# Differential attention: two softmax denominators in one PSUM bank, and no copy of them in SBUF

## The chip, the cores and the metric

One Trainium2 chip, 8 cores. Every core runs the same program on one of the eight batch rows; nothing is exchanged between cores. The metric is the device time of the slowest core in microseconds, lower is better. Engines are TensorE (PE, its weight loads PEld), VectorE (DVE), ScalarE (ACT), GpSimd (POOL) and SyncE (SP).

## The reference

One encoder layer: a token mixer (differential attention of 4 heads beside chunked attention of 8 heads), then cross-attention into 256 memory tokens, then a squared-ReLU MLP, each with a residual and a layer norm. The change lies in the differential attention. Each head has two query/key pairs of dimension 64 and one value of dimension 128; both softmaxes run over all key chunks of 64 up to the query's own chunk:

```python
s = jnp.einsum('bqhtd,bkhtd->bthqk', qb, k).astype(jnp.float32)
allowed = k_chunk[None, :] <= qc[:, None]
p = jax.nn.softmax(jnp.where(allowed, s, NEG_INF), axis=-1)
a = p[:, 0] - lam * p[:, 1]
return jnp.einsum('bhqk,bkhe->bqhe', a.astype(v.dtype), v)
...
return rms_norm(o, subln_g) * (1.0 - lambda_init)
```

The sequence has 2048 tokens, in 16 key tiles of 128 and 4 query blocks of 512.

## The kernel before

The program records its operations in one order for all engines; each engine runs its own in that order, and waits are put in where a tile (in SBUF or a PSUM bank) is read or written by another engine. So the order of the calls in the loop at lines 671 to 693 is the order on every engine. The stages follow one another: projections and rotary, differential attention, chunked attention, output projection with layer norm, cross-attention, MLP.

Scores are held transposed, keys on the partitions. For a head h and a query block G, `diff_qk_burst` (L595) computes one key tile's scores for the two softmaxes t = 0, 1: two matmuls that contract over 64 rows, on the two halves of the array's rows, into two neighbouring banks (4 and 5 or 6 and 7, in turn). `diff_exps` (L606) turns them into probabilities in bf16: one activation of 128x1024 for a tile below the diagonal, two smaller ones (64 columns masked by a bias, then the rest) on the diagonal, where the columns shrink to 512, 384, 256 and 128. `diff_av_burst` (L620) then runs four matmuls: for each t the values into bank t, and a 128x128 block of ones, `ones_bf`, into bank 2+t. The ones make every partition of bank 2+t the sum over the keys, that is the softmax's denominator, already spread over all 128 partitions.

The loop runs one key tile ahead with the scores: scores of tile kt+1, activations of tile kt, burst of tile kt. A group (h, G) has 4G+4 key tiles. At its end `diff_epilogue1` (L635) takes the logarithm of the two denominator banks to the SBUF tiles `fs[0]`, `fs[1]` on ScalarE and copies the two value banks to SBUF on VectorE. The rest is put off into the next group: after that group's first activations comes `diff_epilogue2a` (L645), with two exponentials of the negated logarithms, two multiplies by them, the combination with lambda, and the square; after its third tile (G = 0) or its fourth comes `diff_epilogue2b` (L659), with the sum of squares as one matmul with ones into a score bank, two activations for the inverse root, and the result. The last group's two parts stand at lines 692 and 693. The chunked attention that follows uses banks 0 to 7 in a similar loop. `mm` with `skip=True` (a matmul that adds to an open group) is line 274 in the profile, other matmuls 277, `act` without a bias 284, with one 286, `tt` 296, `vcopy` 293, `stt` 305.

Of the kernel before, what the change touches and what calls it, by code (L numbers as in the profile page):

```python
# [13 lines left out]
AF = mybir.ActivationFunctionType  # L14
ALU = mybir.AluOpType
# [218 lines left out]
def build_program(stop_after=99, debug=()):  # L234
# [25 lines left out]
    with ExitStack() as st:  # L260
        AR = st.enter_context(nc.sbuf_tensor("arena", [128, ARENA_BYTES // 4], F32))
        PSALL = st.enter_context(nc.psum_tensor("psall", [128, 8 * 512], F32))
        PS = [PSALL[:, i * 512:(i + 1) * 512] for i in range(8)]
# [3 lines left out]
        RPS = [Res(f"ps{i}") for i in range(8)]  # L267
# [4 lines left out]
        def mm(out, lhsT, rhs, start, stop, reads, writes, skip=False):  # L272
            if skip:
                S.op("pe", lambda e: e.matmul(out, lhsT, rhs, start=start, stop=stop, skip_group_check=True),  # L274
                     reads=reads, writes=writes)
            else:
                S.op("pe", lambda e: e.matmul(out, lhsT, rhs, start=start, stop=stop), reads=reads, writes=writes)  # L277
# [4 lines left out]
        def act(out, in_, func, reads, writes, scale=1.0, bias=None):  # L282
            if bias is None:
                S.op("act", lambda e: e.activation(out, in_, func, scale=scale), reads=reads, writes=writes)  # L284
            else:
                S.op("act", lambda e: e.activation(out, in_, func, bias=bias, scale=scale),  # L286
                     reads=reads, writes=writes)
# [4 lines left out]
        def vcopy(out, in_, reads, writes):  # L292
            S.op("dve", lambda e: e.tensor_copy(out, in_), reads=reads, writes=writes)  # L293

        def tt(out, in0, in1, op, reads, writes):
            S.op("dve", lambda e: e.tensor_tensor(out, in0, in1, op), reads=reads, writes=writes)  # L296
# [7 lines left out]
        def stt(out, in0, scalar, in1, op0, op1, reads, writes):  # L304
            S.op("dve", lambda e: e.scalar_tensor_tensor(out, in0, scalar, in1, op0, op1),  # L305
                 reads=reads, writes=writes)
# [18 lines left out]
        ones_bf, r_ob = A.bf16(128, 1, "onesb")  # L325
# [106 lines left out]
        V = v_flat.rearrange("p (t n) -> p t n", t=NT)  # L432
# [117 lines left out]
        if stop_after >= 2:  # L550
# [39 lines left out]
            fs = []  # L590
# [4 lines left out]
            def diff_qk_burst(h, G, kt):  # L595
                q0 = G * 512
                r = kt - 4 * G
                a = 0 if r < 0 else 128 * r
                bs = (4 + 2 * (kt % 2), 5 + 2 * (kt % 2))
                for t in range(2):  # L600
                    rows = slice(t * 64, (t + 1) * 64)
                    mm(PS[bs[t]][:, a:512], QKT[rows, 4 + h, kt * 128:(kt + 1) * 128],
                       QKT[rows, h, q0 + a:q0 + 512], True, True, reads=[r_qkt[4 + h], r_qkt[h]],
                       writes=[RPS[bs[0]], RPS[bs[1]]] if t == 0 else [RPS[bs[1]]])

            def diff_exps(h, G, kt):  # L606
                r = kt - 4 * G
                sl = kt % 2
                pp = pspair(4 + 2 * sl)
                pt2, rpt = ptp[sl]  # L610
                wr = [RPS[4 + 2 * sl], RPS[5 + 2 * sl], rpt]
                if r < 0:
                    act(pt2, pp, AF.Exp, [], wr, scale=0.125)
                    return
                a = 128 * r
                act(pt2[:, :, a:a + 64], pp[:, :, a:a + 64], AF.Exp, [R_CF], wr, scale=0.125, bias=maskb)
                if a + 64 < 512:
                    act(pt2[:, :, a + 64:512], pp[:, :, a + 64:512], AF.Exp, [], wr, scale=0.125)

            def diff_av_burst(h, G, kt, first):  # L620
                r = kt - 4 * G
                a = 0 if r < 0 else 128 * r
                rp = [pts[2 * (kt % 2)][1], pts[2 * (kt % 2) + 1][1]]
                n = 0
                for t in range(2):
                    pt, rpt = pts[2 * (kt % 2) + t]
                    for (bank, lhs) in ((t, V[:, kt, h * 128:(h + 1) * 128]), (2 + t, ones_bf)):
                        st_ = first[bank]
                        first[bank] = False
                        mm(PS[bank][:, a:512], lhs, pt[:, a:512], st_, False,  # L630
                           reads=(rp if n == 0 else [rpt]) + [r_v[kt], R_OB],
                           writes=[RPS[0], RPS[1], RPS[2], RPS[3]] if n == 0 else [RPS[bank]], skip=True)
                        n += 1

            def diff_epilogue1(h, G, par):  # L635
                lz0, rlz0 = fs[0]
                lz1, rlz1 = fs[1]
                o0, ro0 = fs[2 + 4 * par]
                o1, ro1 = fs[3]
                act(lz0, PS[2][:], AF.Ln, [], [RPS[2], rlz0])  # L640
                act(lz1, PS[3][:], AF.Ln, [], [RPS[3], rlz1])
                vcopy(o0, PS[0][:], [], [RPS[0], ro0])
                vcopy(o1, PS[1][:], [], [RPS[1], ro1])

            def diff_epilogue2a(h, G, par):  # L645
                lz0, rlz0 = fs[0]
                lz1, rlz1 = fs[1]
                o0, ro0 = fs[2 + 4 * par]
                o1, ro1 = fs[3]
                osq, rosq = fs[4]  # L650
                osq_b = osq.bitcast(BF16)[:, 0:512]
                act(lz0, lz0, AF.Exp, [], [rlz0], scale=-1.0)
                act(lz1, lz1, AF.Exp, [], [rlz1], scale=-1.0)
                tt(o0, o0, lz0, ALU.mult, [rlz0], [ro0])
                tt(o1, o1, lz1, ALU.mult, [rlz1], [ro1])
                stt(o0, o1, neglam, o0, ALU.mult, ALU.add, [ro1, R_SM], [ro0])
                tt(osq_b, o0, o0, ALU.mult, [ro0], [rosq])

            def diff_epilogue2b(h, G, par, bk):  # L659
                q0 = G * 512  # L660
                rs_, rrs_ = fs[5]
                o0, ro0 = fs[2 + 4 * par]
                osq, rosq = fs[4]
                osq_b = osq.bitcast(BF16)[:, 0:512]
                mm(PS[bk][:], ones_bf, osq_b, True, True, reads=[rosq, R_OB], writes=[RPS[bk]])
                act(rs_, PS[bk][:], AF.Ln, [R_CF], [RPS[bk], rrs_], scale=1.0 / 128.0, bias=epsc)
                act(rs_, rs_, AF.Exp, [], [rrs_], scale=-0.5)
                stt(ACTT[:, h, q0:q0 + 512], o0, gcol, rs_, ALU.mult, ALU.mult, [ro0, rrs_, R_G],
                    r_actt[G * 4:(G + 1) * 4])

            deferred = None
            dcount = 0
            for h in range(4):
                for G in range(NG):
                    first = {0: True, 1: True, 2: True, 3: True}
                    nkt = 4 * G + 4
                    diff_qk_burst(h, G, 0)
                    for kt in range(nkt):
                        if kt + 1 < nkt:
                            diff_qk_burst(h, G, kt + 1)  # L680
                        diff_exps(h, G, kt)
                        if deferred is not None:
                            if kt == 0:
                                diff_epilogue2a(*deferred)
                            if kt == (2 if nkt == 4 else 3):
                                diff_epilogue2b(*deferred, 4 + 2 * (kt % 2))
                                deferred = None
                        diff_av_burst(h, G, kt, first)
                    diff_epilogue1(h, G, dcount % 2)
                    deferred = (h, G, dcount % 2)  # L690
                    dcount += 1
            diff_epilogue2a(*deferred)
            diff_epilogue2b(*deferred, 6)

            def chunk_geom(G, kt):
# [56 lines left out]
            for hp in range(4):  # L752
                for G in range(NG):
                    kts = list(range(max(0, 4 * G - 4), 4 * G + 4))
                    first = [True, True]
                    n = len(kts)
# [376 lines left out]
```

How the kernel before makes its waits and increments, by code:

```python
            def body(eng, ops=ops):  # L166
                for o in ops:
                    for (s, v) in waits[o]:
                        eng.wait_ge(s, v)
                    ins = o.fn(eng)
                    if o.sig:
                        ins.then_inc(o.sem, 16 if o.dma else 1)
```

## Time and profile before

| | us |
|---|---|
| median of 3 runs | 1532.37 |
| lowest and highest of them | 1530.37, 1612.53 |
| the profiled execution, its own time | 1530.69 |
| span of its slowest core (core 0), first to last instruction | 1529.2 |
| spans of the other cores | 1517.5 to 1526.9 |

The profile is of one execution. Times in a timeline count from the start of the span. A matmul's end is modelled, so rows tell of matmuls by their starts; a row of a timeline that ends in xN stands for N like instructions, and gives their first start and the time to the last end. In brackets is the time for which the engine was idle before the row, and what ended it. PEclk is the TensorE clock that was granted, as a share of 2.4 GHz; it has two levels, 1.2 and 2.4 GHz.

### The profile page before, as it was taken

The page shows a single profiled execution, that of the slowest core. Times are in us where ns is not written, and L with a number is a line of the kernel's source. Part 1 is how long each engine was busy: PE and PEld are TensorE (multiplying, and loading weights), DVE is VectorE, ACT ScalarE, POOL GpSimd, SP SyncE. Part 2 cuts the span into 40 slices and gives each one's busy share as a digit, 9 for nine tenths or more (in the row PEclk, how much of TensorE's full clock was granted, in tenths as well). Part 3 has the DMA queues.
Part 4 walks back from the last instruction along what each step waited for, and adds up shares of the span by engine and source line. Part 5 has one row for each costly group of instructions (what it writes and reads, how often), then busy time and mean ns, then how long its engine had stood idle before and what let it go on. Part 6 is the DMA issues. An engine that isn't in the chain of part 4 may idle for free.

```text
span 1529.2 us, 18181 instructions; the slowest of 8 cores (1517.5 to 1529.2 us)
## 1 busy us (share of the span) xinstructions
PE 1186.4 (78%) x5587; PEld 501.1 (33%) x5696; DVE 748.4 (49%) x1162; ACT 683.5 (45%) x1133; POOL 170.0 (11%) x109
## 2 busy tenths in 40 slices
PE   2689993777777756569647989649999999999971
PEld 1344431222222211113223534224444444444420
DVE  7600385232223144443861235864565565466685
ACT  1333321777777777772681162782102211201343
POOL 1100000000000000000460000450000000000158
PEclk9899996988898976768988999989999999999975
DMA  9423112000000000004403380103113132131023
GB/s 139 69 42 56 29 28 59 1 1 1 1 1 1 1 1 1 1 1 145 105 27 69 50 117 1 28 6 78 29 31 53 28 50 35 28 56 28 14 83 124
DMA packets 41917, 61.66 MB, mean 40 GB/s; under 512 B 2144, under 2 KB 28000, under 8 KB 41824
## 3 DMA queue, kind: packets, MB, share of 16 engines
q0 software_dynamic: 31760, 38.28, 16.4%
q1 hardware_dynamic: 10064, 22.23, 4.4%
q8 instruction: 48, 0.79, 0.2%
q14 instruction: 45, 0.37, 0.1%
HBM read 90.39 MB, written 8.39 MB: 65 GB/s over the span
## 4 chain that ended last, share of the span: by engine, by line
PE 61%; DVE 12%; ACT 11%; issue 9%; DMA 5%; POOL 1%; DVEq 0%; ACTq 0%; POOLq 0%; SPq 0%
PE psall L277 50%; PE psall L274 11%; ACT arena L284 7%; DVE arena L296 5%; ACT arena L290 2%; ACT arena L286 2%; DVE arena L797 2%; DVE arena L798 2%; DMA arena<-x 1%; DVE arena L305 1%; DMA arena<-w_in 1%; DMA arena<-w_mv 1%; POOL arena L821 1%; DVE psall L296 1%; DMA arena<-mem 1%
## 5 line engine op out<-in xcount | busy, mean ns | idle before, releaser
L277 PE MATMUL psall<-arena 128*128 128x512 bf16 (+3 forms) x4348 | 956.2, 383 | 70.6 <-DVE arena L296 28.9
L277 PEld LDWEIGHTS psall<-arena 128*128 128x128 bf16 (+1 forms) x4432 | 405.3, 99 | 633.3 <-issue 210.1
L284 ACT ACTIVATE arena<-psall 128x512 f32<-128x512 f32 (+7 forms) x512 | 342.3, 688 | 407.8 <-PE psall L277 361.5
L274 PE MATMUL psall<-arena 128*128 128x512 bf16 (+3 forms) x839 | 222.1, 382 | 139.4 <-ACT arena L284 78.7
L296 DVE TENSOR_TENSOR arena<-arena 128x512 bf16<-128x512 f32 (+2 forms) x266 | 210.1, 795 | 179.2 <-ACT arena L284 159.4
L296 DVE TENSOR_TENSOR arena<-arena,psall 128x512 f32<-128x512 f32 x224 | 153.3, 687 | 33.4 <-PE psall L277 28.8
L290 ACT CAST arena<-psall 128x512 bf16<-128x512 f32 (+1 forms) x118 | 68.1, 578 | 209.4 <-PE psall L277 209.4
L274 PEld LDWEIGHTS psall<-arena 128*128 128x128 bf16 x864 | 68.7, 102 | 243.7 <-issue 212.8
L821 POOL TENSOR_TENSOR arena<-arena 128x1024 f32<-128x1024 f32 x48 | 114.3, 2383 | 145.2 <-DVE arena L296 144.0
L286 ACT ACTIVATE arena<-arena 128x1 f32<-128x1 f32 x96 | 73.6, 767 | 106.8 <-DVE arena L300 102.4
L296 DVE TENSOR_TENSOR arena<-psall,arena 128x512 f32<-128x512 f32 (+2 forms) x128 | 85.1, 687 | 67.5 <-ACT arena L284 52.1
L280 PE MATMUL psall<-arena 128*128 128x128 bf16 x400 | 36.5, 246 | 100.3 <-ACT arena L290 72.4
L284 ACT ACTIVATE arena<-arena 128x1 f32<-128x1 f32 (+3 forms) x196 | 86.8, 453 | 14.9 <-ACT arena L284 0.2
L293 DVE COPY arena<-psall 128x512 f32<-128x512 f32 (+1 forms) x33 | 21.3, 687 | 135.6 <-PE psall L274 119.3
L305 DVE SCALAR_TENSOR_TENSOR arena<-arena,psall 128x512 f32<-128x512 f32 x96 | 65.7, 685 | 40.0 <-PE psall L277 32.7
L300 DVE TENSOR_SCALAR arena<-arena 128x1 f32<-128x1 f32 (+3 forms) x79 | 21.9, 277 | 120.5 <-ACT arena L284 104.8
L305 DVE SCALAR_TENSOR_TENSOR arena<-arena 128x512 f32<-128x512 f32 (+2 forms) x53 | 38.3, 722 | 62.4 <-ACT arena L284 58.5
L280 PEld LDWEIGHTS psall<-arena 128*128 128x128 bf16 x400 | 29.2, 110 | 118.1 <-issue 115.5
L296 DVE TENSOR_TENSOR psall<-psall,arena 128x512 f32<-128x512 f32 (+1 forms) x76 | 44.8, 599 | 44.0 <-PE psall L277 44.0
L286 ACT ACTIVATE arena<-psall,arena 128x128 bf16<-128x128 f32 (+1 forms) x128 | 51.9, 405 | 30.4 <-PE psall L277 25.7
L315 POOL DMA_DIRECT2D arena<-w_mq x2 | 1.7, 873 | 521.2 <-PE psall L277 521.2
L290 ACT COPY arena<-psall 128x1024 bf16<-128x1024 bf16 x49 | 49.1, 1002 | 23.4 <-PE psall L280 23.4
(26 smaller groups left out, 204.8 us busy)
## 6 DMA issues: line engine op xcount, KB each, us to landing
arena<-x SPq DMA_DIRECT2D x32, 256.0 KB, 3.0
arena<-w_up POOLq DMA_DIRECT2D x8, 1024.0 KB, 8.6
arena<-w_down POOLq DMA_DIRECT2D x8, 1024.0 KB, 8.1
out<-arena SPq DMA_DIRECT2D x16, 512.0 KB, 2.6
arena<-w_in POOLq DMA_DIRECT2D x6, 1024.0 KB, 11.5
arena<-x POOLq DMA_DIRECT2D x16, 256.0 KB, 3.9
arena<-lnp SPq DMA_DIRECT2D x3, 1024.0 KB, 7.1
arena<-w_o POOLq DMA_DIRECT2D x2, 1024.0 KB, 8.8
```

The source lines that it names most:

```text
L274: S.op("pe", lambda e: e.matmul(out, lhsT, rhs, start=start, stop=stop, skip_group_check=True), reads=reads, writes=writes)
L277: S.op("pe", lambda e: e.matmul(out, lhsT, rhs, start=start, stop=stop), reads=reads, writes=writes)
L280: S.op("pe", lambda e: e.transpose(out, in_, ident), reads=reads, writes=writes)
L284: S.op("act", lambda e: e.activation(out, in_, func, scale=scale), reads=reads, writes=writes)
L286: S.op("act", lambda e: e.activation(out, in_, func, bias=bias, scale=scale), reads=reads, writes=writes)
L290: S.op("act", lambda e: e.copy(out, in_), reads=reads, writes=writes)
L296: S.op("dve", lambda e: e.tensor_tensor(out, in0, in1, op), reads=reads, writes=writes)
L300: S.op("dve", lambda e: e.tensor_scalar(out, in0, s1, None, op0), reads=reads, writes=writes)
L305: S.op("dve", lambda e: e.scalar_tensor_tensor(out, in0, scalar, in1, op0, op1), reads=reads, writes=writes)
L797: S.op("dve", lambda e: e.bn_stats(st6[:, 0, :], xt[:, 0:512]), reads=[r_x[t]], writes=[rs])
L798: S.op("dve", lambda e: e.bn_stats(st6[:, 1, :], xt[:, 512:1024]), reads=[r_x[t]], writes=[rs])
L821: S.op("pool", lambda e: e.tensor_tensor(xt, xt, GB[:, 1, :], ALU.add), reads=[R_GB], writes=[r_x[t]])
```

## The change

The ones-matmuls use 64 of the 128 columns of ones. The denominator of t = 0 goes to partitions 0 to 63 and that of t = 1 to partitions 64 to 127 of one bank, `zb`, which is 2 and 3 in turn from group to group. One Ln and one Exp then cover both denominators, in place in that bank; `fs[0]` and `fs[1]` are no longer used here. The multiplies read the bank, and since each denominator now stands on 64 partitions only, each of the two multiplies becomes two of 64 partitions. The bank is held until they are done; the next group works in the other one. The first matmul of a burst is recorded as a writer of banks 0, 1 and zb.

```diff
-                    for (bank, lhs) in ((t, V[:, kt, h * 128:(h + 1) * 128]), (2 + t, ones_bf)):
-                        st_ = first[bank]
-                        first[bank] = False
-                        mm(PS[bank][:, a:512], lhs, pt[:, a:512], st_, False,
+                    for (key, out, lhs) in ((t, PS[t][:, a:512], V[:, kt, h * 128:(h + 1) * 128]),
+                                            (2 + t, PS[zb][t * 64:(t + 1) * 64, a:512], ones_bf[:, 0:64])):
+                        st_ = first[key]
+                        first[key] = False
+                        mm(out, lhs, pt[:, a:512], st_, False,
...
-                act(lz0, PS[2][:], AF.Ln, [], [RPS[2], rlz0])
-                act(lz1, PS[3][:], AF.Ln, [], [RPS[3], rlz1])
+                act(PS[zb][:], PS[zb][:], AF.Ln, [], [RPS[zb]])
...
-                act(lz0, lz0, AF.Exp, [], [rlz0], scale=-1.0)
-                act(lz1, lz1, AF.Exp, [], [rlz1], scale=-1.0)
-                tt(o0, o0, lz0, ALU.mult, [rlz0], [ro0])
-                tt(o1, o1, lz1, ALU.mult, [rlz1], [ro1])
+                act(PS[zb][:], PS[zb][:], AF.Exp, [], [RPS[zb]], scale=-1.0)
+                for (o_, ro_, zl) in ((o0, ro0, 0), (o1, ro1, 64)):
+                    for pl in (0, 64):
+                        tt(o_[pl:pl + 64, :], o_[pl:pl + 64, :], PS[zb][zl:zl + 64, :], ALU.mult,
+                           [], [RPS[zb], ro_])
...
+                    zb = 2 + dcount % 2
```

On TensorE, in the full-width steps of a group, L277 is the score pair and L274 the burst. Before:

```order
L277 MATMUL psall<-arena 128x512 x2
L274 MATMUL psall<-arena 128x512 x4
L277 MATMUL psall<-arena 128x512 x2
L274 MATMUL psall<-arena 128x512 x4
L277 MATMUL psall<-arena 128x512 x3
```

And now:

```order
L277 MATMUL psall<-arena 128x512 x2
L274 MATMUL psall<-arena 128x512
L274 MATMUL psall<-arena 64x512
L274 MATMUL psall<-arena 128x512
L274 MATMUL psall<-arena 64x512
L277 MATMUL psall<-arena 128x512 x2
```

The burst of four equal matmuls has become full, half, full, half; nothing has changed places.

On ScalarE, around the start of a group (L286 and the first L284 of a pair are a diagonal tile, 128x1024 a full-width tile):

```order
-L284 ACTIVATE arena<-psall 128x512 x2
-L284 ACTIVATE arena<-psall 128x1024
-L284 ACTIVATE arena<-arena 128x512 x2
-L284 ACTIVATE arena<-psall 128x1024 x3
```

```order
+L284 ACTIVATE psall<-psall 128x512
+L284 ACTIVATE arena<-psall 128x1024
+L284 ACTIVATE psall<-psall 128x512
+L284 ACTIVATE arena<-psall 128x1024 x3
```

Two Ln ahead of the first tile and two Exp behind it have become one each, in place. On VectorE, from a group's copies to the result:

```order
 L293 COPY arena<-psall 128x512 x2
-L296 TENSOR_TENSOR arena<-arena 128x512 x2
-L305 SCALAR_TENSOR_TENSOR arena<-arena 128x512
-L296 TENSOR_TENSOR arena<-arena 128x512
-L305 SCALAR_TENSOR_TENSOR arena<-arena 128x512
```

```order
+L296 TENSOR_TENSOR arena<-arena,psall 64x512 x4
+L305 SCALAR_TENSOR_TENSOR arena<-arena 128x512
+L296 TENSOR_TENSOR arena<-arena 128x512
+L305 SCALAR_TENSOR_TENSOR arena<-arena 128x512
```

Two multiplies of 128 partitions have become four of 64 that read PSUM; what follows them stands as it did.

## Rows read from the trace of the kernel before

**Rows 1.** The page: the span.

```profile
span 1529.2 us, 18181 instructions; the slowest of 8 cores (1517.5 to 1529.2 us)
```

**Rows 2.** Windows, differential attention: us, busy of PE, PEld, DVE, ACT, POOL, clock, DMA.

```profile
263.00:541.00 278.00, 207.99 (x960) 68.54 (x978) 76.08 (x114) 206.71 (x322) 0.00 (x0) 0.89 0.00 1
```

**Rows 3.** Waits in the same stretch: total us, times, longest us.

```profile
PE psall L274 <- ACT arena L284: 71.7, 58, 16.6
```

**Rows 4.** The chain that ended last, head 2, G = 3: start us, us, what.

```profile
455.05 0.97 PE psall L274 x4
...
460.92 0.93 ACT arena L284
...
463.81 0.50 ACT arena L284
```

**Rows 5.** Timeline of full-width steps at full clock: start us, us, instruction.

```profile
318.26 0.38 PE L274 MATMUL psall<-arena 128*128 128x512 bf16 x1
...
452.02 0.39 PE L277 MATMUL psall<-arena 64*128 64x512 bf16 x2
...
452.34 0.61 PE L274 MATMUL psall<-arena 128*128 128x512 bf16 x2
...
455.00 1.02 PE L274 MATMUL psall<-arena 128*128 128x512 bf16 x4
...
455.96 0.39 PE L277 MATMUL psall<-arena 64*128 64x512 bf16 x2
...
457.64 1.02 PE L274 MATMUL psall<-arena 128*128 128x512 bf16 x4
```

**Rows 6.** Timeline behind the start of a group at half clock (head 1, G = 2).

```profile
355.98 1.86 PE L274 MATMUL psall<-arena 128*128 128x512 bf16 x4 [1.59 <-ACT arena L284]
...
357.78 0.10 PEld L277 LDWEIGHTS psall<-arena 64*128 64x128 bf16 x2 [0.84 <-issue]
357.78 0.61 PE L277 MATMUL psall<-arena 64*128 64x512 bf16 x2
...
358.32 1.40 PE L274 MATMUL psall<-arena 128*128 128x512 bf16 x4
```

**Rows 7.** Timeline of a group's start at full clock (head 2, G = 3).

```profile
441.39 2.00 ACT L284 ACTIVATE arena<-psall 128x512 f32<-128x512 f32 x3 [0.51 <-PE psall L274]
443.27 1.16 ACT L284 ACTIVATE arena<-arena 128x512 f32<-128x512 f32 x2
...
443.54 1.02 PE L274 MATMUL psall<-arena 128*128 128x512 bf16 x4 [1.59 <-ACT arena L284]
...
445.49 1.02 PE L274 MATMUL psall<-arena 128*128 128x512 bf16 x4 [0.60 <-ACT arena L284]
```

**Rows 8.** The same group: the square, its sum's weight load, the burst after it.

```profile
446.26 0.69 DVE L296 TENSOR_TENSOR arena<-arena 128x512 bf16<-128x512 f32 x1
...
448.10 0.10 PEld L277 LDWEIGHTS psall<-arena 128*128 128x128 bf16 x1 [0.27 <-issue]
...
451.07 1.02 PE L274 MATMUL psall<-arena 128*128 128x512 bf16 x3 [1.24 <-ACT arena L284]
```

**Rows 9.** Lines by shape (last: whole span): busy us, mean ns, idle before.

```profile
L274 PEld LDWEIGHTS psall<-arena 128*128 128x128 bf16 x640 | 53.2, 101 | 151.2 <-issue 123.3
L284 ACT ACTIVATE arena<-arena 128x512 f32<-128x512 f32 x48 | 28.5, 634 | 1.5
L296 DVE TENSOR_TENSOR arena<-arena 128x512 f32<-128x512 f32 x32 | 20.7, 689 | 22.3 <-ACT arena L284 22.3
L284 ACT ACTIVATE arena<-psall 128x512 f32<-128x512 f32 x32 | 17.4, 595 | 8.5 <-PE psall L274 8.5
...
L296 DVE TENSOR_TENSOR arena<-psall,arena 64x512 bf16<-64x512 f32 x32 | 21.8, 683 | 46.5 <-ACT arena L284 46.5
```

**Rows 10.** Timeline, head 2, G = 0: the burst behind the sum of squares.

```profile
405.06 1.06 PE L274 MATMUL psall<-arena 128*128 128x256 bf16 x4 [0.62 <-DVE arena L296]
```

**Rows 11.** Timeline: the sum of squares of the last group.

```profile
538.70 1.91 PE L277 MATMUL psall<-arena 128*128 128x512 bf16 x7 [4.78 <-DVE arena L296]
```

More of the change, by code:

```diff
@@ L618, in diff_exps, with diff_av_burst @@
                     act(pt2[:, :, a + 64:512], pp[:, :, a + 64:512], AF.Exp, [], wr, scale=0.125)
-            def diff_av_burst(h, G, kt, first):
+            def diff_av_burst(h, G, kt, first, zb):
                 r = kt - 4 * G
@@ L626, in diff_av_burst, with diff_epilogue1, diff_epilogue2a @@
                     pt, rpt = pts[2 * (kt % 2) + t]
-                    for (bank, lhs) in ((t, V[:, kt, h * 128:(h + 1) * 128]), (2 + t, ones_bf)):
-                        st_ = first[bank]
-                        first[bank] = False
-                        mm(PS[bank][:, a:512], lhs, pt[:, a:512], st_, False,
+                    for (key, out, lhs) in ((t, PS[t][:, a:512], V[:, kt, h * 128:(h + 1) * 128]),
[3 more added lines that the diff above has]
+                        mm(out, lhs, pt[:, a:512], st_, False,
                            reads=(rp if n == 0 else [rpt]) + [r_v[kt], R_OB],
-                           writes=[RPS[0], RPS[1], RPS[2], RPS[3]] if n == 0 else [RPS[bank]], skip=True)
+                           writes=[RPS[0], RPS[1], RPS[zb]] if n == 0 else [RPS[t] if key < 2 else RPS[zb]],
+                           skip=True)
                         n += 1
-            def diff_epilogue1(h, G, par):
-                lz0, rlz0 = fs[0]
-                lz1, rlz1 = fs[1]
+            def diff_epilogue1(h, G, par, zb):
                 o0, ro0 = fs[2 + 4 * par]
                 o1, ro1 = fs[3]
-                act(lz0, PS[2][:], AF.Ln, [], [RPS[2], rlz0])
-                act(lz1, PS[3][:], AF.Ln, [], [RPS[3], rlz1])
+                act(PS[zb][:], PS[zb][:], AF.Ln, [], [RPS[zb]])
                 vcopy(o0, PS[0][:], [], [RPS[0], ro0])
                 vcopy(o1, PS[1][:], [], [RPS[1], ro1])
-            def diff_epilogue2a(h, G, par):
-                lz0, rlz0 = fs[0]
-                lz1, rlz1 = fs[1]
+            def diff_epilogue2a(h, G, par, zb):
                 o0, ro0 = fs[2 + 4 * par]
@@ L651, in diff_epilogue2a, with diff_epilogue2b @@
                 osq_b = osq.bitcast(BF16)[:, 0:512]
-                act(lz0, lz0, AF.Exp, [], [rlz0], scale=-1.0)
-                act(lz1, lz1, AF.Exp, [], [rlz1], scale=-1.0)
-                tt(o0, o0, lz0, ALU.mult, [rlz0], [ro0])
-                tt(o1, o1, lz1, ALU.mult, [rlz1], [ro1])
+                act(PS[zb][:], PS[zb][:], AF.Exp, [], [RPS[zb]], scale=-1.0)
[3 more added lines that the diff above has]
+                           [], [RPS[zb], ro_])
                 stt(o0, o1, neglam, o0, ALU.mult, ALU.add, [ro1, R_SM], [ro0])
                 tt(osq_b, o0, o0, ALU.mult, [ro0], [rosq])
-            def diff_epilogue2b(h, G, par, bk):
+            def diff_epilogue2b(h, G, par, zb, bk):
                 q0 = G * 512
@@ L687, in build_program @@
                                 deferred = None
-                        diff_av_burst(h, G, kt, first)
-                    diff_epilogue1(h, G, dcount % 2)
-                    deferred = (h, G, dcount % 2)
+                        diff_av_burst(h, G, kt, first, zb)
+                    diff_epilogue1(h, G, dcount % 2, zb)
+                    deferred = (h, G, dcount % 2, zb)
                     dcount += 1
```

## The prediction

> **What bounds the kernel now.** First the page: the span is 1529.2 us [rows 1]. The differential attention is the stretch that the change touches. By the program it is 16 groups (four heads, query blocks G = 0 to 3) with 4G+4 key tiles each, so 160 key-tile steps, of which 96 lie below the diagonal at full width and 64 on it. The view by windows gives it 278 us, with TensorE busy for 208, ScalarE for 207, VectorE for 76, and a mean clock of 0.89 [rows 2]. Neither of the first two is full, so the view of waits comes next: TensorE waits for ScalarE's softmax activations for 71.7 us in this stretch [rows 3]. Where it waits is shown by the chain that ended last, for head 2, G = 3: in the full-width steps it runs through TensorE alone (0.97 for a burst), and on the diagonal tiles through ScalarE [rows 4].
>
> The timeline shows one full-width step at full clock [rows 5]. A burst of four matmuls (AV for the values, ones for the denominators) takes 1.02 from first start to last modelled end, a single matmul 0.38, so they start (1.02-0.38)/3 = 0.213 apart. The next score pair starts 0.96 after the burst did (455.00 to 455.96): 4 x 0.213 = 0.85, and 0.11 more. From score pair to burst it is 0.32 where nothing else is waited for (452.02 to 452.34): 0.21 for the pair, whose halves run side by side, and 0.11 more. So whenever TensorE goes between the 64-row score matmuls and the 128-row ones, it loses about 0.1 us. TensorE alone needs 0.96+0.32 = 1.28 a step; two steps take 2.64 (455.00 to 457.64), 1.32 each, so a little of each is still ScalarE's.
>
> **The change, part by part.** (a) *Denominators on half the array's columns.* The count of matmuls stays at four a step and each still streams 512 columns, so no streaming time goes. But the two ones-matmuls now have 64 output columns, at output partitions 0 and 64, and each stands between full-width matmuls: score pair, AV, half, AV, half, score pair. A step had two changes of the array's shape and now has five, three more. The trace of before has no half-column matmul, so the price is bounded. The lower end is 0: the half matmul streams behind the full one as the ones-matmul does now. The nearest row is the change between row shapes, 0.1 us [rows 5]. The upper end is 0.2 on entry, a change plus a weight load laid open (mean 101 ns [rows 9]). I take 0.10, since a change of columns is the same kind of event as a change of rows: 0.30 a step.
>
> The Trainium skill, TensorEngine Tiling (Array Packing), section Key Properties, says that changing the tiling mode, and not only the tile, drains TensorE. By that rule the column form pays as the row form does, which the trace shows for rows only; without it the sum would be the first rival's.
>
> For the G = 3 group of head 2 the gross is 16 x 0.30 = 4.8 us. Some is hidden: 0.04 of slack in each of some nine full steps (0.36); the step with the sum of squares, behind which TensorE idles 1.24 us for ScalarE anyway [rows 8] (0.30); the first and the third diagonal tile, where the chain is ScalarE's [rows 4] (0.30 each); 0.10 in the first step. That is 1.36.
>
> (b) *One logarithm and one exponential in place of two of each.* At a group's start ScalarE runs Ln, Ln, the first softmax tile (2.00 together, of which the tile is 1.02, so 0.49 each), then two Exp (1.16 with a single one at 0.63 [rows 9], so 0.52 each), then the second tile; TensorE waits 1.59 before its first burst and 0.60 before its second [rows 7]. One Ln and one Exp less give 0.49+0.52 = 1.0 a group. The write into PSUM is not in the trace; from PSUM to SBUF the activation took 595 ns, from SBUF to SBUF 634 [rows 9], so I leave its time as it is. Then it is TensorE that is late.
>
> (c) *Four half-partition multiplies in place of two.* Those of 64 partitions took 683 ns elsewhere in the kernel, hardly less than 689 for 128 [rows 9], so 4 x 0.68 against 1.29: 1.45 us more. VectorE is idle around them. Behind them stand the combination, the square, and on TensorE the sum-of-squares matmul, with every later matmul queued behind it. In long groups the square ends at 446.95 and the matmul starts 1.2 later [rows 8], so 1.45-1.0 fits. In groups with G = 0 it is already VectorE that TensorE waits for (0.62 at 405.06) [rows 10]: there the 1.0 is lost and 0.45 added, plus 0.30 for the one step after it that nothing hides, 0.75. After the last group TensorE waits 4.78 us for this chain [rows 11]: 1.45 more, less 0.49, makes 1.0.
>
> *The sum* at full clock: G = 3 4.8-1.36-1.0 = 2.4; G = 2, four full steps fewer, 3.6-1.2-1.0 = 1.4; G = 1 2.4-1.04-1.0 = 0.4; G = 0 0.8. Four heads: 20. The end adds 1.0.
>
> *Half clock.* A mean of 0.89 means that 22% of the 278 us, 61 us, are granted 1.2 GHz, mostly just after a group's start, behind TensorE's pause there. There a burst of four takes 1.86 and a pair side by side 0.61, so matmuls start (1.86-0.61)/3 = 0.42 apart, and a change costs 0.12 (1.80 from burst to pair, 0.54 from pair to burst) [rows 6]. So 61 us are 26 steps of 5 x 0.42 + 2 x 0.12 = 2.34; each pays 3 x 0.02 more (2 us), and at some eight of the twelve starts with G over 0 TensorE, not ScalarE, is late, so the Exp's 0.52 and the hidden 0.10 don't help (5 us). And it should last longer: the clock fell behind TensorE's pauses, and the changes put more pauses into the starts and the diagonal tiles. I estimate 80 us for 61. A step would take 2.70 at half clock and 5 x 0.21 + 5 x 0.10 or a little more, 1.57, at full clock, so a microsecond more at half costs 0.42: 8 us.
>
> Together 20+1+2+5+8 = 36 us on the profiled execution's 1530.7 (1529.2 of span and 1.5 around it), 1567. The median of the runs shown is 1532.4, 0.1% above that execution, so 2.3% slower.
>
> **Rivals.**
> *Column shapes change for free* (not slower). For it: successive full-width matmuls start 0.21 apart with no gap though each has other weights. Against: rows change at 0.1. Then the starts gain 0.49 at eight half-clock starts and 1.0 at four others, -8, the G = 0 groups lose 0.45 three times and the end 1.0: -5.6, so 1525.
> *Half price*, 0.05 a change: of the gross half stays, the loop's slack and the gains stay whole: 0.54, 0.1, -0.34 and 0.6 for the four kinds of group, 3.6 for four heads, 1 for the end, 6 and 3 for the half clock: +14, 1545.
> *The load of the ones lies open too.* Each of 320 entries costs 0.10 more, 32 us gross, of which 1.36/4.8 is hidden: +23, 1590. For it: a score pair's load starts only when its matmul does [rows 6]; against: that start is already in the 0.1.
> The Trainium skill, TensorEngine Tiling (Array Packing), section Feature Incompatibilities, has column tiling exclude Fast Weight Load; it gives no price here, and no row before shows a half-column load.
> *The half clock stays.* With five changes, matmuls stream for 2.10 of a 2.70 us step at half clock where it was 2.10 of 2.34, and if the clock then doesn't rise until well into a group, 190 us instead of 80 are at half: 110 x 0.42 = +46, 1613. Against: in before it rises within one or two bursts of dense steps [rows 6].
>
> **How the numbers follow.** The forecast (0.08 to 0.13 a change, 0 to 15 us of clock) is 1552 to 1585, chance 0.45; free 0.17; half price 0.15; load open 0.13; half clock 0.10. About 2% is what a measurement of this kernel can tell from no change, 1563 here. Of the forecast two thirds lie above it, 0.30; with the last two rivals 0.53 for slower. Within 2%: 0.15 of the forecast, 0.15 of free, 0.15, so 0.45; the remaining 0.02 of free is for faster. The range 1522 to 1612 leaves out half of the first rival and half of the last.
>
> **What would show it.** In the timeline of full-width steps at full clock, burst start to burst start should go from 1.32 to about 1.57, and the gaps AV to half and half to AV to 0.31 from 0.21. If those stay at 0.21, the first rival holds; if half to AV is 0.31 and AV to half 0.41, the third. At a group's start ScalarE should show one activation before the first softmax tile, and TensorE's wait there should fall by 0.5. The multiplies should be four of 0.68. The stretch should take about 315 us, with a mean clock near 0.87; under 0.75 is the last rival. Everything after it should take the time it took.

## The result, and the profile after

The changed kernel takes 1582.66 us (median of 9 runs, 1579.12 to 1725.02) beside 1532.77 for the kernel before (median of 10): a ratio of 1.0327, 95% interval [1.0314, 1.0341]. It is slower by 3.3%, 50 us. The forecast was 1567, slower, with a range up to 1612: the direction is right. The forecast's sum was 36 us on its own base, so 14 of the 50 us are missing from it. (Executions with a die at a lower granted clock are left out of every ratio; of the experiments e5 and e7 too few others remained for one, so their lowest time and single cores are read.)

The span, from the page of the kernel after [rows 1], is 49.5 us longer:

```profile
span 1578.7 us, 18277 instructions; the slowest of 8 cores (1567.3 to 1578.7 us)
```

Where the 50 us lie is best seen by cutting every run at the same two events: the first and the last copies of O0 and O1 out of PSUM (L293), which are the ends of the first and of the last of the 16 groups. The view by windows between them, of the kernel before and then of the kernel after (columns as in [rows 2]):

```profile
269.89:533.85 263.96, 200.94 (x935) 66.33 (x951) 71.68 (x105) 199.44 (x306) 0.00 (x0) 0.91 0.00 1
```

```profile
270.21:579.37 309.16, 266.88 (x952) 79.52 (x952) 93.42 (x135) 186.74 (x276) 0.00 (x0) 0.85 0.00 1
```

The stretch is 45.2 us longer, and TensorE is busy 66 us more in it with the same matmuls streaming the same columns (the counts in brackets differ because some matmul records are missing). ScalarE is busy 13 us less: 30 Ln and Exp fewer (306 to 276 instructions). VectorE has 30 instructions more. The mean granted clock fell from 0.91 to 0.85. A clock of c between the levels 1.2 and 2.4 GHz means (1-c)/0.5 of the time at the lower one: 48 us before, 93 after. The eight cores of a run differ by some us: their stretch is 261.6 to 266.9 us before and 308.1 to 311.0 after. Before the first copies nothing changed (269.9 and 270.2). Behind the last ones the wait for the last square is 1.5 us longer (below), and the rest of the difference is no more than the cores of one run differ by.

One full-width step at full clock, from the timeline of the kernel after [rows 5]:

```profile
489.50 0.10 PEld L274 LDWEIGHTS psall<-arena 128*128 128x128 bf16 x1 [0.23 <-issue]
489.51 1.38 PE L274 MATMUL psall<-arena 128*128 128x512 bf16 x4
...
489.82 0.11 PEld L274 LDWEIGHTS psall<-arena 128*64 128x64 bf16 x1 [0.23 <-issue]
490.16 0.10 PEld L274 LDWEIGHTS psall<-arena 128*128 128x128 bf16 x1 [0.23 <-issue]
490.48 0.11 PEld L274 LDWEIGHTS psall<-arena 128*64 128x64 bf16 x1 [0.23 <-issue]
490.81 0.10 PEld L277 LDWEIGHTS psall<-arena 64*128 64x128 bf16 x2 [0.23 <-issue]
490.82 0.39 PE L277 MATMUL psall<-arena 64*128 64x512 bf16 x2
...
491.14 1.38 PE L274 MATMUL psall<-arena 128*128 128x512 bf16 x4
491.33 1.02 ACT L284 ACTIVATE arena<-psall 128x1024 bf16<-128x1024 f32 x1 [0.61 <-PE psall L277]
...
492.77 1.38 PE L274 MATMUL psall<-arena 128*128 128x512 bf16 x4
```

Burst to burst it takes 1.63 (489.51 to 491.14 to 492.77) where it took 1.32 [rows 5]. Each of these weight loads starts within 0.01 us of its matmul (489.50 and 489.51, 490.81 and 490.82), so the loads show the inner starts: 489.50, 489.82, 490.16, 490.48, 490.81. From full to half it is 0.32, half to full 0.34, full to half 0.32, half to score pair 0.33. Equal matmuls start 0.213 apart [rows 5]; each change of shape costs 0.11 (into the half columns) or 0.12 (out of them). ScalarE now waits 0.61 for the scores in every such step. Before, TensorE and ScalarE were busy nearly alike in the stretch (201 and 199 us); now TensorE is the late one, and the chain that ended last [rows 4] shows the same, for head 2, G = 3 (start us, us, what):

```profile
489.57 1.31 PE psall L274 x4
490.88 0.32 PE psall L277 x2
491.21 1.31 PE psall L274 x4
...
499.33 1.10 PE psall L274 x4
500.60 0.90 PE psall L274 x4
501.60 0.74 PE psall L274 x4
```

It runs through TensorE alone, now over the diagonal tiles too (the last three rows), where ScalarE had been the chain [rows 4].

A group's start at half clock (head 3, G = 1; [rows 6 and 7] answer to it):

```profile
513.78 0.58 ACT L284 ACTIVATE psall<-psall 128x512 f32<-128x512 f32 x1 [1.22 <-PE psall L274]
514.35 1.02 ACT L284 ACTIVATE arena<-psall 128x1024 bf16<-128x1024 f32 x1
515.27 0.59 ACT L284 ACTIVATE psall<-psall 128x512 f32<-128x512 f32 x1
...
515.51 2.26 PE L274 MATMUL psall<-arena 128*128 128x512 bf16 x4 [0.87 <-ACT arena L284]
...
515.96 3.06 DVE L296 TENSOR_TENSOR arena<-arena,psall 64x512 f32<-64x512 f32 x4 [1.60 <-ACT psall L284]
...
517.71 0.61 PE L277 MATMUL psall<-arena 64*128 64x512 bf16 x2
...
518.24 1.18 PE L274 MATMUL psall<-arena 128*128 128x512 bf16 x2
```

One Ln, one Exp, and four multiplies that take 3.06 together where two took 1.29. A step at half clock takes 2.73 (515.51 to 518.24). The lines by shape [rows 9] and the waits [rows 3] of this stretch:

```profile
L296 DVE TENSOR_TENSOR arena<-arena,psall 64x512 f32<-64x512 f32 x64 | 43.9, 686 | 28.7 <-ACT psall L284 23.4 <-DVE arena L296 0.5
L274 PEld LDWEIGHTS psall<-arena 128*64 128x64 bf16 x320 | 35.6, 111 | 78.9 <-issue 73.5
L274 PEld LDWEIGHTS psall<-arena 128*128 128x128 bf16 x320 | 31.3, 98 | 130.5 <-issue 125.4
...
L284 ACT ACTIVATE psall<-psall 128x512 f32<-128x512 f32 x32 | 18.9, 590 | 18.3 <-PE psall L274 16.9 <-PE psall L277 1.2
```

```profile
ACT arena L284 <- PE psall L277: 54.5, 56, 1.7
PE psall L274 <- ACT arena L284: 53.0, 32, 17.9
...
PE psall L277 <- DVE arena L296: 11.9, 6, 6.3
```

TensorE's wait for the softmax tiles fell to 53.0 us, and ScalarE now waits 54.5 us for scores. The last row is the sum of squares waiting for the square: 11.9 us in six places, 6.3 of it behind the last group (4.78 before, [rows 11]). In the timeline of head 2, G = 0 that wait has grown to 2.07, from 0.62 [rows 10]:

```profile
429.27 0.58 PE L277 MATMUL psall<-arena 128*128 128x512 bf16 x1 [2.07 <-DVE arena L296]
```

### The profile page after: what moved, and what is told of

It is laid out like the page before. It is cut to its first block, busy times and chain, and to the rows that moved or that the text cites. A ratio compares the mean times of both kernels' runs of the same rounds, so it can differ in the third digit from the quotient of the medians.

```text
span 1578.7 us, 18277 instructions; the slowest of 8 cores (1567.3 to 1578.7 us)
## 1 busy us (share of the span) xinstructions
PE 1261.8 (80%) x5696; PEld 514.7 (33%) x5696; DVE 771.2 (49%) x1194; ACT 669.8 (42%) x1101; POOL 169.9 (11%) x109
## 4 chain that ended last, share of the span: by engine, by line
PE 64%; DVE 14%; ACT 8%; issue 7%; DMA 4%; POOL 1%; DVEq 1%; POOLq 0%; ACTq 0%; SPq 0%
PE psall L277 49%; PE psall L274 15%; DVE arena L296 6%; ACT arena L284 5%; DVE arena L796 2%; DVE arena L797 2%; ACT arena L290 2%; DVE arena L305 2%; ACT arena L286 1%; DMA arena<-w_in 1%; DMA arena<-w_mv 1%; DVE psall L296 1%; DMA arena<-x 1%; POOL arena L820 1%; DMA arena<-mem 1%
## 5 line engine op out<-in xcount | busy, mean ns | idle before, releaser
L277 PE MATMUL psall<-arena 128*128 128x512 bf16 (+5 forms) x4432 | 966.1, 385 | 71.4 <-DVE arena L296 37.8
L277 PEld LDWEIGHTS psall<-arena 128*128 128x128 bf16 (+1 forms) x4432 | 405.2, 99 | 611.9 <-issue 189.0
L284 ACT ACTIVATE arena<-psall 128x512 f32<-128x512 f32 (+6 forms) x480 | 326.6, 694 | 424.9 <-PE psall L277 384.3
L274 PE MATMUL psall<-arena 128*128 128x512 bf16 (+3 forms) x864 | 292.2, 403 | 113.6 <-ACT arena L284 60.7
L296 DVE TENSOR_TENSOR arena<-arena 128x512 bf16<-128x512 f32 (+3 forms) x234 | 189.4, 809 | 157.1 <-ACT arena L284 137.2
L296 DVE TENSOR_TENSOR arena<-arena,psall 128x512 f32<-128x512 f32 (+1 forms) x288 | 196.9, 687 | 62.6 <-PE psall L277 27.8
L274 PEld LDWEIGHTS psall<-arena 128*128 128x128 bf16 x864 | 82.3, 105 | 302.0 <-issue 288.5
L286 ACT ACTIVATE arena<-arena 128x1 f32<-128x1 f32 x96 | 73.7, 767 | 108.7 <-DVE arena L300 103.9
L293 DVE COPY arena<-psall 128x512 f32<-128x512 f32 (+1 forms) x33 | 21.3, 686 | 160.0 <-PE psall L274 143.9
L286 ACT ACTIVATE arena<-psall,arena 128x128 bf16<-128x128 f32 (+1 forms) x128 | 51.9, 405 | 56.9 <-PE psall L277 52.4
L284 ACT ACTIVATE arena<-arena 128x1 f32<-128x1 f32 (+3 forms) x164 | 68.3, 417 | 15.1 <-ACT arena L284 0.4
L280 PEld LDWEIGHTS psall<-arena 128*128 128x128 bf16 x400 | 29.3, 111 | 116.8 <-issue 113.9
## 6 DMA issues: line engine op xcount, KB each, us to landing
arena<-w_in POOLq DMA_DIRECT2D x6, 1024.0 KB, 12.4
```

The lines of the kernel that those rows point to most:

```text
L280: S.op("pe", lambda e: e.transpose(out, in_, ident), reads=reads, writes=writes)
```

## The experiments

The theory: the five changes of column or row shape a step cost about 0.1 us each, and they are the loss. Its rivals: the epilogue (half-partition multiplies, activations in PSUM) is the loss; or the half-column weight loads are, whatever the order. Edits are shown against the kernel after, unless said otherwise. "The stretch" is the time from the first copies to the last.

**e1, full columns again.** Both denominators into all 128 partitions of one bank, so both terms are divided by the sum of the two:

```diff
-  (2 + t, PS[zb][t * 64:(t + 1) * 64, a:512], ones_bf[:, 0:64])):
+  (2, PS[zb][:, a:512], ones_bf)):
```

> The changed kernel with the ones-matmuls at all 128 columns, both adding into the one bank, so that no step changes the array's shape for them; Ln, Exp and the four multiplies stay as changed. What is divided by is the sum of both denominators. Shape theory (each change to or from 64 columns costs about 0.1 us and the rest is clock that follows): the loss goes and the gain at the group starts shows, 1525 us, 1515 to 1532; about 50 us of half clock between the first and the last group's copies, as before. Epilogue rival (the loss comes from the four multiplies out of PSUM, the later square and the held bank): no better than the changed kernel, 1570 to 1585.

Measured: 1542.33 us, ratio to the kernel before 1.0055 [1.0040, 1.0070]. The view by windows over the stretch:

```profile
270.77:538.98 268.21, 200.52 (x953) 66.10 (x951) 93.42 (x136) 185.36 (x276) 0.00 (x0) 0.92 0.00 1
```

40 of the 50 us go with the half columns alone: TensorE's busy time is back at 200.5, the clock at 0.92. The epilogue rival falls as the main cause. But 1525 was expected, and 9 us remain above the kernel before although ScalarE does less. The view of waits of the same kernel shows where:

```profile
PE psall L277 <- DVE arena L296: 17.4, 11, 2.2
```

Within the stretch TensorE waits 17.4 us in eleven places for the square. The timeline of one of them, a long group:

```profile
444.13 1.29 DVE L293 COPY arena<-psall 128x512 f32<-128x512 f32 x2 [9.33 <-PE psall L274]
...
446.67 3.06 DVE L296 TENSOR_TENSOR arena<-arena,psall 64x512 f32<-64x512 f32 x4 [1.25 <-ACT psall L284]
...
450.69 0.69 DVE L296 TENSOR_TENSOR arena<-arena 128x512 bf16<-128x512 f32 x1
...
451.64 0.38 PE L277 MATMUL psall<-arena 128*128 128x512 bf16 x1 [1.35 <-DVE arena L296]
```

The square, last of the chain behind the multiplies, ends at 451.4, and TensorE stands still for 1.35 before its sum.

**e2, half columns alone.** The kernel before, with the ones-matmuls on 64 columns, each still into its own bank, and Ln and Exp over these 64 partitions; the other half of the channels of each term stays undivided. The edit of the matmuls:

```diff
-  for (bank, lhs) in ((t, V[...]), (2 + t, ones_bf)):
-      mm(PS[bank][:, a:512], lhs, ...)
+  for (bank, pr, lhs) in ((t, slice(0, 128), V[...]),
+                          (2 + t, slice(t * 64, t * 64 + 64), ones_bf[:, 0:64])):
+      mm(PS[bank][pr, a:512], lhs, ...)
```

> The kernel before with the ones-matmuls at 64 columns alone, in banks 2 (partitions 0 to 63) and 3 (64 to 127); two Ln, two Exp on 64 partitions each, two multiplies of 128 partitions as before, so half of the channels of each term stay undivided. Shape theory: all of the loss and none of the gain at the starts, 1580 to 1597. Epilogue rival: as before, 1530 to 1536.

Measured: 1589.08 us, 1.0363 [1.0346, 1.0381]; the stretch 318.0 us, its clock 0.82. The one edit put into the kernel before, with its own epilogue and all its activations, costs more than the whole change does.

**e3, four changes a step.** The burst in the order ones, values, values, ones:

```diff
-  for t in range(2):
-      for (key, out, lhs) in ...
+  for key in (2, 0, 1, 3):
+      t = key % 2
```

> The changed kernel with the burst in the order ones, values, values, ones: four changes of the array's shape a step in place of five, the same four matmuls and the same number of loads of 64 columns. Shape theory: 160 x 0.12 us x 0.75 not hidden = 14 us less, and some of the half clock back, 1555 to 1570. Load theory (what costs is loading 64 columns, wherever it stands): no change from 1583, 1577 to 1587.

Measured: 1566.44 us, 1.0200 [1.0183, 1.0217]; the stretch 295.2 us. Its bursts at full clock, in the timeline:

```profile
483.17 1.27 PE L274 MATMUL psall<-arena 128*64 128x512 bf16 x4
...
484.70 1.27 PE L274 MATMUL psall<-arena 128*64 128x512 bf16 x4
```

1.53 a step where the kernel after takes 1.63: one change fewer, 0.10 less, with all 320 half-column loads still there. Over the 156 steps of the stretch 14.0 us went, 0.09 each, on the slowest core; the seven others take 291.1 to 292.1 us, which makes 17 us, 0.11 each. The time at the lower level is shorter too (by the medians of the eight cores 69 us, 92 in the kernel after), so not all of that is the steps' own.

**e4, three changes a step.** The order values, values, ones, ones: `for key in (0, 1, 2, 3)`.

> The changed kernel with the burst in the order values, values, ones, ones: three changes a step, and the two ones-matmuls stand next to each other on different halves of the columns. Shape theory: if they still run one after the other, 1535 to 1555; if they run side by side as the two score matmuls on the halves of the rows do (starts 4 ns apart), 0.21 a step goes besides and the time falls below before's, 1505 to 1525. Load theory: 1575 to 1587 if one after the other, 1545 to 1560 side by side.

Measured: 1545.84 us, 1.0072 [1.0057, 1.0087]; the stretch 276.0 us. In the timeline at full clock:

```profile
464.45 0.93 PE L274 MATMUL psall<-arena 128*128 128x512 bf16 x4
...
464.97 0.11 PEld L274 LDWEIGHTS psall<-arena 128*64 128x64 bf16 x2 [0.42 <-issue]
...
465.80 0.93 PE L274 MATMUL psall<-arena 128*128 128x512 bf16 x4
...
467.00 0.93 PE L274 MATMUL psall<-arena 128*128 128x512 bf16 x4
```

Two steps take 2.55, 1.28 each: TensorE's part, 1.20 where nothing else is waited for (465.80 to 467.00), is below the 1.28 that the kernel before needs [rows 5]. Two neighbouring half-column matmuls run side by side, as the two halves of a score pair do. Yet 1505 to 1525 was expected. The full step was right and the total was not, so the loss is to be sought at the starts; in the stretch the square is again waited for, 15.9 us in ten places, and the clock is 0.82:

```profile
269.17:545.18 276.01, 207.81 (x953) 53.83 (x953) 93.41 (x135) 184.78 (x276) 0.00 (x0) 0.82 0.00 1
```

Two suspects then: the square that comes late, or the clock (99 us at the lower level).

**e5, two multiplies.** e1 with its four multiplies as two of 128 partitions (both terms still divided by the sum):

```diff
-  for (o_, ro_, zl) in ((o0, ro0, 0), (o1, ro1, 64)): ...
+  tt(o0, o0, PS[zb][:], ALU.mult, [], [RPS[zb], ro0])
+  tt(o1, o1, PS[zb][:], ALU.mult, [], [RPS[zb], ro1])
```

> The kernel of the run with full-width ones in one bank, with two multiplies of 128 partitions out of that bank in place of four of 64 (both terms are again divided by the sum of the denominators). Late-square theory (what ate the gain at the starts is the square that comes late behind four multiplies, for which TensorE waits 17 us in 11 places): the square comes 1.5 us earlier, the wait falls to the 5 us at the end, and the time to 1525 to 1532. Rival (the in-place Ln and Exp in PSUM, or the held bank, costs it): 1538 to 1543 as with four.

Measured: 1521.55 us at the lowest, below the range. On cores 0 to 3 the stretch takes 248.6 to 250.7 us, against 266.4 to 269.7 on the cores of e1, and the waits for the square are 2.6 to 3.9 us. The time at the lower level is half of e1's too (21 to 24 us against 41 to 48). So what e1 loses, it loses to the two further multiplies, and the rival falls.

**e6, a fuller start.** e4 with six more 128x512 matmuls, ones by V into the free bank, ahead of each group's first burst:

```diff
+  if kt == 0 and dcount > 0:
+      for _ in range(6):
+          mm(PS[zb][:], ones_bf, V[:, 0, 0:512], True, True, ...)
```

> The kernel of the run with values, values, ones, ones, plus six matmuls of 128x512 into the free denominator bank ahead of each group's first burst (15 groups; what they write is overwritten by the group's own start). They stand where TensorE waits for ScalarE. Clock theory (of that kernel's time much is the 96 us at half clock behind its pauses): half clock between the first and the last copies falls to 40 to 65 us and the time from 1546 to 1515 to 1532, though there is more work. Rival (its time is set by the steps themselves, by ScalarE and the changes of shape): no gain, 1543 to 1560.

Measured: 1547.97 us, 1.0094 [1.0076, 1.0112]. The time at the lower level falls from 99 to 72 us (clock 0.87), and the stretch stays at 276.7. The clock theory misses on both counts. Yet this is no test of what the clock is worth, for the fillers take time themselves. At the five starts that come at half clock they outlast the pause, as at head 2, G = 0, in the timeline (the row of five holds fillers, the next one is the burst):

```profile
417.27 2.34 PE L277 MATMUL psall<-arena 128*128 128x512 bf16 x5 [0.33 <-DVE arena L293]
419.40 1.63 PE L274 MATMUL psall<-arena 128*128 128x512 bf16 x4
```

At these five the first burst starts 3.5 to 3.7 us behind the copies where it starts 2.1 behind them in e4, 7.5 us together.

**e7, the epilogue one tile later.** e4 with Ln, Exp, the multiplies and the square issued behind the second tile's activation, and the sum of squares at the fourth tile (G = 0) or the fifth:

```diff
-  act(PS[zb][:], PS[zb][:], AF.Ln, [], [RPS[zb]])    # at the group's end
...
+  act(PS[zb][:], PS[zb][:], AF.Ln, [], [RPS[zb]])    # ahead of Exp
...
-  if kt == 0:
+  if kt == 1:
       diff_epilogue2a(*deferred)
-  if kt == (2 if nkt == 4 else 3):
+  if kt == (3 if nkt == 4 else 4):
```

> The kernel of the run with values, values, ones, ones, with Ln put off too: Ln, Exp and the multiplies come behind the next group's second activations, the sum of squares a step later (at the fourth tile for G = 0, else the fifth). Two activations leave the path at each start. If the pauses at the starts and the half clock behind them are what that kernel loses: 1505 to 1528, half clock 50 to 75 us. If the half clock comes from thinner steps: 1535 to 1546, half clock 85 to 100 us.

Measured: 1551.14 us at the lowest, the stretch 279.9, with 106 us at the lower level: no gain, and outside both ranges. It puts off the square together with the matmul that waits for it, so it says nothing of that wait, and why it is slower than e4 stays open.

**e8, 96 columns.** Ones on 96 columns, both into partitions 0 to 95 of the bank, Ln, Exp and all four multiplies on 64 of them (divided by the sum). The array is to stay in its full-column form, as the expectation says, but the load is no full one. The edit of the matmuls:

```diff
-  (2 + t, PS[zb][t * 64:(t + 1) * 64, a:512], ones_bf[:, 0:64])):
+  (2, PS[zb][0:96, a:512], ones_bf[:, 0:96])):
```

> The changed kernel with 96 columns of ones in place of 64, both terms' sums adding into partitions 0 to 95 of the one bank; by the built program such a matmul keeps the 128-column tile that the values have. Ln and Exp work on 64 partitions, the four multiplies as changed, from partitions 0 to 63. Shape theory (the change of the tile's shape costs): as with all 128 columns, 1538 to 1545. Load theory (any load narrower than 128 columns, or a short one, costs): near the changed kernel, 1565 to 1590.

Measured: 1540.24 us, 1.0043 [1.0027, 1.0059], as e1. Its loads, by shape, and a burst in the timeline:

```profile
L274 PEld LDWEIGHTS psall<-arena 128*96 128x96 bf16 x320 | 42.2, 132 | 19.1 <-issue 4.5
```

```profile
460.16 1.02 PE L274 MATMUL psall<-arena 128*128 128x512 bf16 x4
```

The burst takes the 1.02 of four full matmuls [rows 5], so no change of form is paid in it. The loads, at 132 ns, are longer than those of 64 columns (111) and cost nothing: in front of one, PEld is idle for 0.06 us in the mean (19.1 over 320), so they follow the load before them and run beside a matmul. The load rival falls: a load of fewer columns is not what is paid, a change of form is. What takes the 0.11 at a change is not shown. Among the equal matmuls of the kernel before, four loads are done in 0.55, ahead of matmuls that start 0.213 apart from 455.00 on [rows 5]:

```profile
454.98 0.55 PEld L274 LDWEIGHTS psall<-arena 128*128 128x128 bf16 x4 [0.23 <-issue]
```

At a change the load starts only with its matmul, with PEld idle for 0.23 before it (490.81 and 490.82 in the kernel after), and takes 0.10 itself. Whether the array has to run empty, or a load lies open that was not fetched early, no run tells apart.

**e9, e10, e11, the sum of squares later.** One edit, put into e1 (e9, which divides by the sum as e1 does), the kernel after (e10) and e4 (e11, which computes all that the reference does):

```diff
-  if kt == (2 if nkt == 4 else 3):
+  if kt == (3 if nkt == 4 else 5):
       diff_epilogue2b(*deferred, 4 + 2 * (kt % 2))
```

> The kernel with full-width ones in one bank and four multiplies, with the sum of squares put off: at the fourth tile in place of the third for G = 0, at the sixth in place of the fourth else. All work stays. Late-square theory (TensorE's wait for the square, 17 us in 11 places, and the half clock behind it took the gain): most of what two multiplies gave comes back, 1522 to 1532. Rival (the two more multiplies cost as such, by their time on VectorE or by reading PSUM): 1537 to 1543.

> The changed kernel with the sum of squares put off in the same way. With five changes of shape a step TensorE is late itself; its wait for the square is 11.9 us, 6.3 of it at the end. Shape theory: 5 us and a little clock come back, 1570 to 1580. If the late square is most of the change's loss: 1535 to 1555.

> The kernel with values, values, ones, ones and the sum of squares put off in the same way. It waits 15.9 us for the square in 10 places. Late-square theory: 1522 to 1535, and half clock between the first and the last copies down from 96 to 60 to 80 us. If its shorter steps, not the waits, keep the clock down: 1538 to 1547 and 90 to 100 us.

Measured: e9 1526.51 us, 0.9965 [0.9952, 0.9978], the stretch 255.8. e10 1.0302 [1.0282, 1.0323], the stretch 304.6. e11 1525.07 us, 0.9955 [0.9939, 0.9972], the stretch 256.4. The late square costs e1 and e4 12.4 and 19.6 us of the stretch, the kernel after only 4.5 (12.5, 18.1 and 4.6 by the medians of the eight cores). In e1 that is two thirds of what the two further multiplies cost by e5; the rest is not traced. The waits and the window of e11:

```profile
PE psall L274 <- ACT arena L284: 56.8, 49, 18.1
...
PE psall L277 <- DVE arena L296: 10.2, 4, 6.3
```

```profile
270.47:526.86 256.39, 200.60 (x954) 53.54 (x953) 93.15 (x135) 184.79 (x276) 0.00 (x0) 0.85 0.00 1
```

TensorE's wait for the softmax tiles, 71.7 us before [rows 3], is 56.8: that is what the packing buys at the starts. Of the 10.2 us for the square 6.3 are the last group's. The clock is no better than in the kernel after (0.85), and the stretch is 53 us shorter. e11 is faster than both kernels: 0.45% under before, 3.6% under after. But e9, which has no half-column matmul at all, gains as much within the noise. What the two share is one Ln and one Exp less at each start; the shorter steps of the side-by-side pair show no gain of their own.

**e12, the control.** The late sum of squares in the kernel before, nothing else:

> The kernel before with the sum of squares put two steps later (one in the groups of four tiles); nothing else is changed. It tells how much of the gain of the paired order with the late sum (1525.1, ratio 0.9955) is the late sum's and how much the packing's. Before, TensorE waits for the square 4.8 us at the end and only 0.6 elsewhere, so the theory that the packing, in an order without isolated half columns, earns its gain itself at the starts gives no change here: 1529 to 1536, ratio 0.997 to 1.003. The rival, that putting the sum off is the whole gain (it stood in a pause of TensorE anyway, and away from the start it delays no tile there), gives 1521 to 1527, ratio about 0.995.

Measured: 1534.61 us, 1.0005 [0.9995, 1.0015]; the stretch 265.9 us. The wait for the square, in the view of waits, is the last group's alone, as before:

```profile
PE psall L277 <- DVE arena L296: 4.8, 1, 4.8
```

So moving the sum alone buys nothing. The gain of e11 is that of both denominators in one bank; the later place keeps the longer epilogue from eating it.

## Why the prediction was right, and what it mis-sized

The direction, the cause and the range were right; the measured time lies near the upper end of the forecast's own 1552 to 1585. Several sizes were off, most of all the time at half clock, and one step, the one on the multiplies, was wrong, though this kernel feels little of it.

*(a) The shape changes: right, and the bulk of the loss.* Five changes a step (after) 1.63 us, four (e3) 1.53; with full columns (e1, e8) about 40 us of the 50 are gone; half columns alone (e2) bring 1.036. "I take 0.10 ... 0.30 a step" measured 0.11 on entry and 0.12 on leaving: TensorE's own part of a step went from 1.28 to 1.63, 0.35 for three changes. That is 0.05 more in each of the 96 full steps, some 5 us. The Trainium skill, TensorEngine Tiling (Array Packing), section Key Properties, says that a change of tiling mode drains TensorE. That each change of columns has a price agrees with it; that the array drains meanwhile is not shown (e8).

*(b) The starts: right in kind, a little less in size.* One Ln and one Exp went (0.58 and 0.59 in place, so activations inside PSUM cost what [rows 9] has for the others). From a group's last matmul to the next group's first burst it was mostly 2.35 at full clock, and is 2.00 now and 1.97 in e1: 0.35 to 0.38 gained instead of 0.49. The two Ln of before began 0.20 behind the start of the burst's last matmul, the single one begins 0.32 behind it (at most starts of e1), since both denominators must be complete. At twelve starts that is 1.4 us.

*(c) The multiplies: the step "1.45-1.0 fits" was wrong, and the kernel after hides it.* It took the whole 1.0 of the two activations as a head start for the multiplies. In the kernel before, at the start of head 2, G = 3:

```profile
441.35 1.29 DVE L293 COPY arena<-psall 128x512 f32<-128x512 f32 x2 [9.33 <-PE psall L274]
...
444.01 1.29 DVE L296 TENSOR_TENSOR arena<-arena 128x512 f32<-128x512 f32 x2 [1.38 <-ACT arena L284]
```

The multiplies start 2.66 behind the copies, and the second Exp ends only at 443.27 + 1.16 = 444.43 [rows 7]: the first multiply ran beside it. So one Exp less brings them little. In e1 they start 2.54 behind the copies in this group; over the 15 starts they come 0.1 to 0.45 earlier than before, not 1.0. One multiply takes 0.69, as taken, but four take 3.06 with the gaps between them, so 1.77 more than two did, not 1.45. The square, 5.60 behind the copies before (446.95), ends 7.25 behind them in e1 (451.38); over the 15 starts it comes 1.3 to 1.7 later, where 0.45 was forecast. In the kernel after TensorE is late itself and waits for it at only five of 15 starts, and putting the sum later gives back only 4.5 us of the stretch (e10). Once the shape changes are gone it shows: 12.4 us in e1, 19.6 in e4. The wait in head 2, G = 0 came out as its step had it, 0.62 + 0.45 + 1.0 = 2.07, but by luck: the square was 1.70 later there, not 0.45, and the two like waits are 1.79 and 0.82. The end paid 1.5, not 1.0.

*Half clock: right in sign, half in size.* "I estimate 80 us for 61", 19 more at the lower level; the records show 45 more (48 to 93). With steps of 2.73 and 1.63 a microsecond at half clock costs 1 - 1.63/2.73 = 0.40, so 18 us in place of 8. This is the term that was off most: 10 of the 14 missing us, with 5 from (a) and about 2 from (b) and the end. That adds up to somewhat more than 14, and it is worked out, not shown: no run changed the clock alone. e6 raised it with matmuls that took time of their own.

*The rivals.* Free changes and half price fall by the timeline (0.32 to 0.34 between starts). The first one's 1525 is what e9 measures (1526.5), but only with the sum of squares moved: without that (e1) the ratio is 0.9 percentage points higher, 14 us. The open load, 0.10 more on each entry, falls by the same rows (0.32 into the half columns where it asked for 0.41) and by e8. The Trainium skill, TensorEngine Tiling (Array Packing), section Feature Incompatibilities, says that column tiling excludes Fast Weight Load; the mean loads of 111 ns for 64 columns and 98 for 128 agree with it, but it decides nothing here. A clock that stays at half did not come: 93 us, not 190.

## What to carry to other kernels

Before putting a matmul on fewer columns, count how often the array's shape changes in a step and price each at about 0.1 us, as measured here: the same packing was 3.3% slower with the half-column matmuls spread out and 0.45% faster with the two side by side and one consumer moved. When an edit frees one engine and lengthens another's chain, look for the instruction that waits for that chain: a gain of 0.4 us at a start is gone if the square behind it comes 1.4 us later. Count what the chain gains by its own first instruction, which may have run beside the one that goes. A stall may stay hidden behind a larger loss, so after undoing the larger one read the waits again.

## What the runs showed that was not expected

Two half-column matmuls of the ones, at output partitions 0 and 64, run side by side when they follow each other: e4's loads for both come as one piece of 0.11 us (x2, 464.97), and a burst of four takes 0.93 where four full ones take 1.02 in spite of one change of shape more. A weight load of fewer columns is the longer one in the mean: 98 ns for 128 columns and 111 for 64 (the kernel after), 132 for 96 (e8). And the time at the lower clock alone did not tell which kernel is faster: e11 has more of it than the kernel before (77 us against 48 on the slowest core, medians of the eight cores 65 against 46) and is faster.
